# Prompt attention and sample attention as one stage of a decoder trunk on one core

## The chip, the cores and the metric

One core of one Trainium2 chip runs the whole program once. The metric is the device time of that core in microseconds (us). Each kernel was run several times; the profile is one further execution. TensorE (PE in rows), VectorE (DVE), ScalarE (ACT), GpSimd (POOL) and SyncE (SP) each run their own instructions in the order in which they were written, and semaphores tie them together.

## What is computed

The program is one inference step of a two-layer decoder: 512 prompt tokens and eight samples of eight new tokens each share all weights. The attention of layer 1 is where the change lies. It has eight heads. The queries and keys of a head are split in two halves of 64, each half gives its own map, and the output is the first map minus lambda times the second, times the values.

```
s   = concat(q . k for each segment) * scale + bias      # two maps c = 0, 1 per head
s   = where(dist >= 0, s, -inf)
pr  = softmax(s)
a   = pr[:, :, 0] - lam * pr[:, :, 1]
o   = a @ v
```

For the prompt the only segment is the prompt itself (512 by 512, causal, no past). A sample attends to 256 past tokens, whose keys and values are fetched by page from a cache, and to its own eight new ones. After attention come a norm per head and the output projection.

## The kernel before, in words

All matrices of this stage are float32 and lie with channels or tokens on the 128 partitions. A float32 matmul shows as two records of TensorE, a transpose as one.

`attention` (L2632) opens one outer stage with the tiles that both parts share (`Sampling`, L2582) and then runs two stages one after the other, with a barrier of all engines between them.

**Prompt** (`prompt_attention`, L2641). The work goes by 32 steps: eight heads, and in each four blocks of 128 queries, `qb` = 0 to 3 in that order. A step has a width of (qb + 1) * 128 keys. Per step TensorE computes two score maps (`score`, L2763; the two halves lie on different 64 rows of the array, each map in a PSUM bank of its own), VectorE adds the bias and takes the maximum (`read_scores`, L2809 and L2813), ScalarE takes the exponentials and their sums (`exponentiate`, L2864), VectorE makes the combined map (`mix_maps`, L2820 to L2827), TensorE turns it in blocks of 128 (`turn`, L2773), ScalarE copies it back (`keep_turned`, L2873), TensorE multiplies by the values (`combine`, L2783), and ScalarE keeps the output (`keep_output`, L2878). Each of these tiles has two buffers. The order on TensorE is written by hand: scores two steps ahead, the turn of this step, the combination of the step before. VectorE reads the scores one step ahead and then mixes this step's maps. GpSimd first copies the head's queries, keys and values into staging tiles (L2739 to L2741), two heads ahead; it then issues the gathers of the first four samples' pages (L2620). SyncE issues the two first bias tiles, then lambda's vectors, the page numbers, 16 small loads of the samples' bias (L2608), the stores of keys and values, and one further bias tile per head.

**Samples** (`sample_attention`, L2896). GpSimd blanks three tiles (L2940 to L2942), VectorE spreads the queries of the sample into a block-diagonal tile (`spread_queries`, L2956). Per sample TensorE computes the scores of all heads (8 matmuls against the past keys, L3027, 8 against the new ones, L3030), VectorE reads them (L2974 to L2979), ScalarE takes exponentials (L3006), VectorE scales (L2983 to L2989), TensorE turns three blocks (L3039, L3040) and combines with the values: 24 matmuls of 16 columns of weights (L3050, L3051). Scores of the next sample are issued before the turn of this one, and the combination comes one sample later. Pages of samples 4 to 7 are fetched by GpSimd when a buffer comes free. After four samples and at the end, eight small matmuls fold the two maps together (`fold_maps`, L3061), and ScalarE copies the result out.

Of the kernel before, what the change touches and what calls it, by code (L numbers as in the profile page):

```python
# [27 lines left out]
P = 128  # L28
D = 1024
# [2602 lines left out]
def attention(nc, dr, cst, qk, v, out):  # L2632

    with Stage(nc, "at") as st:
        lam = st.sb("lam", [P, 4])
        samples = Sampling(nc, dr, st)
        prompt_attention(nc, dr, cst, qk, v, out, lam, samples)
        sample_attention(nc, dr, cst, qk, v, out, lam, samples)


def prompt_attention(nc, dr, cst, qk, v, out, lam, samples):  # L2641

    NQB = TP // P

    def after(n, k, qb):
        return (n, k, qb + 1) if qb + 1 < NQB else (n + 1, 1 - k, 0)

    def before(n, k, qb):  # L2650
        return (n, k, qb - 1) if qb else (n - 1, 1 - k, NQB - 1)

    def early(m, least):

        return isinstance(m, int) and m < least

    def steps(eng, start, stride, end):

        def head(n, k):
            for qb in range(NQB):  # L2660
                here = (n, k, qb)
                static = isinstance(n, int)
                last = static and n == H - 1 and qb == NQB - 1
                stride(here, None if last else after(*here),
                       None if static and n == 0 and qb == 0 else before(*here))

        start(0, 0, 0)
        head(0, 0)
        head(1, 1)
        with eng.Fori(1, H // 2 - 1) as i:  # L2670
            for k in range(2):
                head(i * 2 + k, k)
        head(H - 2, 0)
        head(H - 1, 1)
        end(H - 1, 1, NQB - 1)

    with Stage(nc, "pa") as st:
        qs = st.sb("qs", [P, 2, TP])
        ks = st.sb("ks", [P, 2, TP])
        vs = st.sb("vs", [P, 2, NQB, P])  # L2680
# [5 lines left out]
        at_ = st.sb("at", [P, 2, TP])  # L2686
        s_ps = st.ps("s_ps", [P, 2, 2, 512])
        t_ps = st.ps("t_ps", [P, 2, 512])
        o_ps = st.ps("o_ps", [P, 2, 512])
        lv = st.sb("lv", [P, 4, CHD])  # L2690
        pr = st.sb("pr", [P, 2, CHD])
        s2 = st.sb("s2", [P, 2])
# [3 lines left out]
        bias_in = [st.sem(f"bias_in{k}") for k in range(2)]  # L2696
        staged = st.sem("staged")
        scored = st.sem("scored")
        sc_read = st.sem("sc_read")
# [6 lines left out]
        o_taken = st.sem("o_taken")  # L2706
        with st.block() as block:

            @block.sync
            def _(sp):  # L2710
                def load(i, k, first):
                    n = i * 2 + k
                    src = dr["bias_skew"][bass.ds(n if first else sp.snap(n), 1)]
                    if not first:
                        sp.wait_ge(sc_read, (n - 1) * NQB)
                    sp.dma_start(bias[:, k, :], src.rearrange("a p n -> p (a n)")).then_inc(bias_in[k], 16)

                for k in range(2):
                    load(0, k, True)
                sp.dma_start(lv[:], dr["c_lam"]).then_inc(lam_in, 16)  # L2720
# [6 lines left out]
                with sp.Fori(1, H // 2) as i:  # L2727
                    for k in range(2):
                        load(i, k, False)
                sp.wait_ge(samples.landed, 16 * samples.loads)  # L2730

            @block.gpsimd
            def _(pool):

                def stage(i, k, first):
                    n = i * 2 + k
                    if not first:
                        pool.wait_ge(o_ready, (n - 1) * NQB)
                    pool.tensor_copy(qs[:, k, :], qk[:, bass.ds(n, 1), 0:TP].rearrange("p a n -> p (a n)"))  # L2739
                    pool.tensor_copy(ks[:, k, :], qk[:, bass.ds(n + H, 1), 0:TP].rearrange("p a n -> p (a n)"))  # L2740
                    pool.tensor_copy(vs[:, k, :, :], v[:, 0:NQB, bass.ds(n * P, P)]).then_inc(staged, 1)  # L2741

                for k in range(2):
                    stage(0, k, True)
                pool.wait_ge(samples.rows_ready, 1)
                for n in range(samples.BUFS):
                    samples.fetch_keys(pool, n)
                    samples.fetch_values(pool, n)
                with pool.Fori(1, H // 2) as i:
                    for k in range(2):  # L2750
                        stage(i, k, False)

            @block.tensor
            def _(pe):
                def score(n, k, qb):
                    m = n * NQB + qb
                    if qb == 0:
                        pe.wait_ge(staged, n + 1)
                    if not early(m, 2):
                        pe.wait_ge(sc_read, m - 1)  # L2760
                    for c in range(2):
                        rows = slice(c * CHD, (c + 1) * CHD)
                        last = pe.matmul(s_ps[:, qb % 2, c, 0:(qb + 1) * P], qs[rows, k, qb * P:(qb + 1) * P],  # L2763
                                         ks[rows, k, 0:(qb + 1) * P], start=True, stop=True)
                    last.then_inc(scored, 1)

                def turn(n, k, qb):
                    m = n * NQB + qb
                    pe.wait_ge(a_ready, m + 1)
                    if not early(m, 2):  # L2770
                        pe.wait_ge(at_ready, m - 1)
                    for kb in range(qb + 1):
                        last = pe.transpose(t_ps[:, qb % 2, kb * P:(kb + 1) * P], a[:, qb % 2, kb * P:(kb + 1) * P],  # L2773
                                            cst["ident"])
                    last.then_inc(turned, 1)

                def combine(n, k, qb):
                    m = n * NQB + qb
                    pe.wait_ge(at_ready, m + 1)
                    if not early(m, 2):  # L2780
                        pe.wait_ge(o_taken, m - 1)
                    for kb in range(qb + 1):
                        last = pe.matmul(o_ps[:, qb % 2, 0:P], vs[:, k, kb, :], at_[:, qb % 2, kb * P:(kb + 1) * P],  # L2783
                                         start=(kb == 0), stop=(kb == qb))
# [607 lines left out]
```

## Time and profile before

| | us |
|---|---|
| median of 3 runs (4282.85 to 4286.47) | 4285.74 |
| the profiled execution | 4283.51 |
| its span, first to last instruction | 4281.4 |
| prompt stage in the span | 2350.5 to 2472.5 |
| sample stage in the span | 2472.5 to 2600.6 |
| TensorE busy over the whole span | 3868.6 (90%) |
| VectorE busy over the whole span | 2980.8 (70%) |
| mean granted clock of TensorE | 0.933 |

The profiled execution is 2.1 us longer than its span and 2.2 us under the median of the runs. Times of rows are counted from the span's first instruction. "Granted clock" is the share of TensorE's full 2.4 GHz that the chip gave it; 0.50 is 1.2 GHz. In a timeline, a row merges neighbouring instructions of one kind on an engine: its start, how long they took together, their count, and in square brackets how long the engine stood idle before them and what ended that.

### The profile page before, as it was taken

The numbers are of one execution on the slowest core, as the hardware profiler recorded it, in microseconds if no ns is written. First come the engines' busy times: TensorE is split into PE (matmuls) and PEld (weight loads), VectorE is DVE, ScalarE is ACT, GpSimd is POOL, SyncE is SP. The second block draws the span as 40 slices with busy tenths as digits, with TensorE's granted clock in tenths as the row PEclk, the third lists the DMA queues.
The fourth block names the chain that finished last, engine by engine and source line by source line (L and its number), as shares of the span: only waits on it lengthen the run. The fifth ranks groups of instructions, "written<-read, shape, count | busy, mean of one in ns | idle before, by whom it ended". The sixth has DMA issues, their size and how long they took to land. (4 is left out here: it accounts for less than half of the span.)

```text
span 4281.4 us, 59232 instructions
## 1 busy us (share of the span) xinstructions
PE 3868.6 (90%) x22235; PEld 3652.5 (85%) x22235; DVE 2980.8 (70%) x6134; ACT 1675.9 (39%) x3004; POOL 1532.7 (36%) x976
## 2 busy tenths in 40 slices
PE   5978699997999899999898688999998998999997
PEld 5966598997999899998895465989988998999997
DVE  7872336899888788887412823357998886888883
ACT  4531033342777333333311511323336774333332
POOL 1200133776333333332320211337773333333332
PEclk8985799999999999999998797999999999999998
DMA  2110124887888999997120321238877889999972
GB/s 100 40 33 23 59 79 139 281 287 229 305 307 314 348 355 356 355 354 246 50 74 27 139 79 40 74 121 270 283 255 276 315 300 343 355 355 355 356 267 77
DMA packets 407763, 922.96 MB, mean 216 GB/s; under 512 B 27288, under 2 KB 200152, under 8 KB 403129
## 3 DMA queue, kind: packets, MB, share of 16 engines
q1 hardware_dynamic: 310712, 566.85, 38.4%
q0 software_dynamic: 96768, 352.36, 23.4%
q8 instruction: 176, 2.88, 0.3%
q14 instruction: 107, 0.87, 0.1%
HBM read 799.55 MB, written 119.55 MB: 215 GB/s over the span
## 5 line engine op out<-in xcount | busy, mean ns | idle before, releaser
L199 PE MATMUL p1e_y_ps<-p1e_w,p1e_v_parts 128*128 128x416 f32 x3072 | 582.5, 352 | 16.0 <-DVE p1e_w L182 16.0
L199 PEld LDWEIGHTS p1e_y_ps<-p1e_w,p1e_v_parts 128*128 128x128 f32 x3072 | 576.7, 188 | 21.8 <-issue 16.3
L199 PE MATMUL p0e_y_ps<-p0e_w,p0e_v_parts 128*128 128x416 f32 x3072 | 581.9, 351 | 14.0 <-DVE p0e_w L182 14.0
L199 PEld LDWEIGHTS p0e_y_ps<-p0e_w,p0e_v_parts 128*128 128x128 f32 x3072 | 576.1, 188 | 19.8 <-issue 14.3
L199 PE MATMUL p0s_s_ps<-p_xn,p0s_u_parts 128*128 128x416 f32 x1824 | 352.9, 355 | 5.9 <-POOL p0s_u_parts L182 5.8
L199 PE MATMUL p1s_s_ps<-p_xn,p1s_u_parts 128*128 128x416 f32 x1824 | 352.1, 355 | 5.9 <-POOL p1s_u_parts L182 5.8
L199 PEld LDWEIGHTS p0s_s_ps<-p_xn,p0s_u_parts 128*128 128x128 f32 x1824 | 346.0, 191 | 9.2 <-POOL p0s_u_parts L182 7.2
L199 PEld LDWEIGHTS p1s_s_ps<-p_xn,p1s_u_parts 128*128 128x128 f32 x1824 | 345.4, 191 | 9.1 <-POOL p1s_u_parts L182 7.2
L2400 POOL DMA_INDIRECT p1e_fetched<-peer_v_dram,p_row_v x160 | 214.3, 1339 | 377.9 <-DVE p1e_total L2443 347.3
L2400 POOL DMA_INDIRECT p0e_fetched<-peer_v_dram,p_row_v x160 | 212.7, 1329 | 379.2 <-DVE p0e_total L2443 348.6
L199 PE MATMUL p1g_s_ps<-p_xn,p1g_u_parts 128*128 128x416 f32 x1248 | 249.5, 356 | 7.7 <-DVE p1g_u_parts L182 7.7
L199 PE MATMUL p0g_s_ps<-p_xn,p0g_u_parts 128*128 128x416 f32 x1248 | 249.9, 356 | 7.2 <-DVE p0g_u_parts L182 7.2
L199 PEld LDWEIGHTS p0g_s_ps<-p_xn,p0g_u_parts 128*128 128x128 f32 x1248 | 233.5, 191 | 8.4 <-DVE p0g_u_parts L182 7.6
L199 PEld LDWEIGHTS p1g_s_ps<-p_xn,p1g_u_parts 128*128 128x128 f32 x1248 | 232.4, 190 | 9.6 <-DVE p1g_u_parts L182 8.1
L182 POOL TENSOR_TENSOR p1s_u_parts<-p1s_ut,p1s_u_parts 128x1024 fp32r<-128x1024 f32 x76 | 184.9, 2434 | 104.4 <-ACT p1s_u_parts L177 103.7
L182 POOL TENSOR_TENSOR p0s_u_parts<-p0s_ut,p0s_u_parts 128x1024 fp32r<-128x1024 f32 x76 | 184.5, 2429 | 99.6 <-ACT p0s_u_parts L177 98.7
L2443 DVE SCALAR_TENSOR_TENSOR p0e_total<-p0e_fetched,p0e_row_w,p0e_total 128x1024 f32<-128x1024 f32 x160 | 204.8, 1280 | 3.9 <-issue 0.4
L2443 DVE SCALAR_TENSOR_TENSOR p1e_total<-p1e_fetched,p1e_row_w,p1e_total 128x1024 f32<-128x1024 f32 x160 | 204.7, 1279 | 3.5
L1705 POOL DMA_INDIRECT p1g_fetched<-peer_u_rows_dram,p_row_u x80 | 122.9, 1536 | 234.6 <-DVE p_row_s L1714 222.3
L1705 POOL DMA_INDIRECT p0g_fetched<-peer_u_rows_dram,p_row_u x80 | 123.4, 1542 | 231.6 <-DVE p_row_s L1714 219.5
L2255 ACT ACTIVATE p0v_grid<-p0g_gp 128x512 f32<-128x512 f32 x104 | 115.9, 1115 | 59.1 <-PE p0g_gp L2223 59.0
L2255 ACT ACTIVATE p1v_grid<-p1g_gp 128x512 f32<-128x512 f32 x104 | 115.8, 1113 | 58.3 <-PE p1g_gp L2223 58.2
(699 smaller groups left out, 8174.2 us busy)
## 6 DMA issues: line engine op xcount, KB each, us to landing
p0s_ut<-peer_ut_dram SPq DMA_DIRECT2D x76, 512.0 KB, 4.7
p1s_ut<-peer_ut_dram SPq DMA_DIRECT2D x76, 512.0 KB, 4.5
p0v_vt<-peer_v_dram SPq DMA_DIRECT2D x32, 1024.0 KB
p0v_grid<-peer_v_dram SPq DMA_DIRECT2D x32, 1024.0 KB
p1v_vt<-peer_v_dram SPq DMA_DIRECT2D x32, 1024.0 KB
p1v_grid<-peer_v_dram SPq DMA_DIRECT2D x32, 1024.0 KB, 15.4
p0g_ut<-peer_ut_dram SPq DMA_DIRECT2D x52, 512.0 KB, 10.8
gates<-p0v_grid SPq DMA_DIRECT2D x13, 2048.0 KB, 7.9
```

The costliest lines, as they stand in the source:

```text
L182: return eng.tensor_tensor(rest.bitcast(F32R), x, high, ALU.subtract)
L199: last = pe.matmul(out(a), weights(wp).bitcast(F32R), moving(xp, a).bitcast(F32R), start=start and m == 0, stop=stop and m == len(PRODUCTS ...
L1705: pool.indirect_dma_start(self.fetched[:, n % self.RING, :], None, self.src, bass.IndirectOffsetOnAxis(ap=self.rows[:, g:g + 1], axis=0))\
L2255: act.activation(grid[:, k, :, 4 * r:4 * r + 4].rearrange("p j w -> p w j"), gp[:, r % 2, :, :], ACT.Copy).then_inc(taken, 1)
L2400: pool.indirect_dma_start(fetched[:, g % RING, :], None, dr["peer_v_rows"], bass.IndirectOffsetOnAxis(ap=rows[:, g:g + 1], axis=0))\
L2443: dve.scalar_tensor_tensor(out=to, in0=fetched[:, g % RING, :], scalar=row_w[:, g:g + 1], in1=to, op0=ALU.mult, op1=ALU.add).then_inc(summ ...
```

## The change

The two inner stages become one. The 32 prompt steps are written out one by one, in the order `qb` = 0, 2, 1, 3 within each head. At eight of these steps, `AT`, a sample's scores follow the prompt's work of the step on TensorE; its turn follows two steps later and its combination three. VectorE and ScalarE take the sample's work at fixed places of the same steps. TensorE reads queries, keys and values where they lie, so that GpSimd's staging copies go. PSUM is cut anew: wide steps (`qb` 2, 3) have the two banks of `wide_ps`, narrow ones (`qb` 0, 1) share the one bank of `narrow_ps`, where the second map waits for the first (`map_scored`). The turned map, the output of a step, and the samples' scores and turn have one bank each, the samples' scores and turn the same one. SyncE's first loads come in another order: page numbers, the samples' bias and lambda's vectors ahead of the first bias tile. VectorE finds the page rows before it reads the first scores. Both folds come at the end, into `wide_ps`.

The removed lines are those of the two functions above; of the new `attention` this is the core (functions that only have new names and one buffer instead of two are left out, among them `mix_maps` and the sample's `x_exponentiate`, `x_keep_turned` and `x_keep_output`):

```diff
+    NQB = TP // P
+    STEPS = [(n, qb) for n in range(H) for qb in (0, 2, 1, 3)]
+    AT = (2, 6, 9, 13, 16, 20, 23, 27)
+    NK = NB * TS
+    QW = H * (P + 16)
+    GB = 4
...
+        wide_ps = st.ps("wide_ps", [P, 2, 512])
+        narrow_ps = st.ps("narrow_ps", [P, 2, 256])
+        t_ps = st.ps("t_ps", [P, 512])
+        o_ps = st.ps("o_ps", [P, 512])
+        x_ps = st.ps("x_ps", [P, 512])
+        x_o_ps = st.ps("x_o_ps", [P, D])
+        x_s_ps = x_ps[:, 0:PAST + NK]
+        x_t_ps = x_ps[:, 0:(NP + 1) * P].rearrange("p (n k) -> p n k", k=P)
...
+        def scores_of(m, c):
+            qb = STEPS[m][1]
+            return (wide_ps if qb >= 2 else narrow_ps)[:, c, 0:(qb + 1) * P]
...
                 samples.load_pages(sp)
                 samples.load_bias(sp)
+                sp.dma_start(lv[:], dr["c_lam"]).then_inc(lam_in, 16)
+                load(0)
+                load(1)
...
+                pool.wait_ge(samples.rows_ready, 1)
+                for n in range(BUFS):
+                    samples.fetch_keys(pool, n)
+                    samples.fetch_values(pool, n)
                 for b in range(BUFS, NB):
+                    pool.wait_ge(x_scored, b - BUFS + 1)
                     samples.fetch_keys(pool, b)
+                    pool.wait_ge(x_o_ready, b - BUFS + 1)
                     samples.fetch_values(pool, b)
...
+                def score(m):
+                    n, qb = STEPS[m]
+                    if m >= 2:
+                        pe.wait_ge(sc_read, m - 1)
+                    for c in range(2):
+                        rows = slice(c * CHD, (c + 1) * CHD)
+                        if c and qb < 2:
+                            pe.wait_ge(map_scored, sum(z < 2 for _, z in STEPS[:m + 1]))
+                        last = pe.matmul(scores_of(m, c), qk[rows, n, qb * P:(qb + 1) * P],
+                                         qk[rows, n + H, 0:(qb + 1) * P], start=True, stop=True)
+                        if c == 0 and qb < 2:
+                            last.then_inc(map_scored, 1)
+                    last.then_inc(scored, 1)
...
+                def x_score(b):
+                    pe.wait_ge(qd_ready, b + 1)
+                    pe.wait_ge(samples.k_in[b % BUFS], 16 * NP * (b // BUFS + 1))
+                    if b:
+                        pe.wait_ge(x_at_ready, b)
...
+                def x_turn(b):
+                    pe.wait_ge(x_a_ready, b + 1)
...
+                def x_combine(b):
+                    pe.wait_ge(x_at_ready, b + 1)
+                    pe.wait_ge(samples.v_in[b % BUFS], 16 * NP * (b // BUFS + 1))
+                    if b >= GB:
+                        pe.wait_ge(x_o_kept, b - GB + 1)
...
+                def fold_maps(n):
+                    pe.wait_ge(x_o_kept, (n + 1) * GB)
...
+                score(0)
+                score(1)
+                for m in range(len(STEPS)):
+                    if m + 2 < len(STEPS):
+                        score(m + 2)
+                    turn(m)
+                    if m:
+                        combine(m - 1)
+                    if m - 2 in AT:
+                        x_turn(AT.index(m - 2))
+                    if m - 3 in AT:
+                        x_combine(AT.index(m - 3))
+                    if m in AT:
+                        x_score(AT.index(m))
+                combine(len(STEPS) - 1)
+                pe.wait_ge(fold_ready, 1)
+                pe.wait_ge(sc_read, len(STEPS))
+                fold_maps(0)
+                fold_maps(1)
...
+                def x_read(b):
+                    dve.wait_ge(x_scored, b + 1)
+                    dve.scalar_tensor_tensor(out=x_sc[:, 0:PAST], in0=x_s_ps[:, 0:PAST], scalar=CHD ** -0.5,
+                                             in1=bpast[:, 0:PAST], op0=ALU.mult, op1=ALU.add)
+                    dve.scalar_tensor_tensor(out=x_sc[:, PAST:], in0=x_s_ps[:, PAST:PAST + NK], scalar=CHD ** -0.5,
+                                             in1=bnew[:, b * NK:(b + 1) * NK], op0=ALU.mult, op1=ALU.add)
+                    dve.drain()
...
+                    if b + 2 < NB:
+                        spread_queries(b + 2)
...
+                def x_scale(b):
+                    dve.wait_ge(x_exped, b + 1)
+                    dve.reciprocal(x_sm[:], x_sm[:])
+                    dve.drain()
+                    dve.tensor_scalar(x_sm[:], x_sm[:], lam[:, 2:3], None, ALU.mult)
...
+                dve.wait_ge(samples.landed, 16 * samples.loads)
+                samples.find_rows(dve, cst["part"])
+                read_scores(0)
...
+                for m in range(len(STEPS)):
+                    if m + 1 < len(STEPS):
+                        read_scores(m + 1)
+                    mix_maps(m)
+                    dve.drain()
+                    if m - 2 in AT:
+                        x_scale(AT.index(m - 2))
+                    if m - 1 in AT:
+                        x_read(AT.index(m - 1))
...
+                for m in range(len(STEPS)):
+                    if m + 1 < len(STEPS):
+                        exponentiate(m + 1)
+                    keep_turned(m)
+                    if m:
+                        keep_output(m - 1)
+                    if m - 2 in AT:
+                        x_keep_turned(AT.index(m - 2))
+                    if m - 1 in AT:
+                        x_exponentiate(AT.index(m - 1))
+                    if m - 4 in AT:
+                        x_keep_output(AT.index(m - 4))
+                keep_output(len(STEPS) - 1)
+                for n in range(2):
+                    keep_folded(n)
...
```

## Rows read from the trace of the kernel before

**Rows 1.** Windows of both stages; length, busy time of PE, PEld, DVE, ACT, POOL, clock, DMA share, GB/s.

```profile
2350.50:2472.50 122.00, 77.44 (x368) 52.98 (x368) 94.24 (x233) 59.84 (x194) 29.94 (x40) 0.70 0.34 127
2472.50:2600.60 128.10, 118.30 (x696) 76.08 (x696) 17.27 (x66) 18.22 (x42) 19.36 (x19) 0.85 0.20 66
2370.00:2463.00 93.00, 64.49 (x318) 44.55 (x318) 78.71 (x193) 50.14 (x168) 18.67 (x26) 0.75 0.29 109
2484.00:2564.00 80.00, 80.00 (x534) 56.45 (x534) 15.45 (x57) 13.59 (x34) 15.08 (x16) 1.00 0.32 106
2572.00:2596.00 24.00, 23.42 (x94) 8.42 (x92) 0.00 (x0) 1.56 (x2) 0.00 (x0) 0.50 0.00 1
```

**Rows 2.** Timeline, VectorE, one prompt head: start us, duration us, instruction, [idle before].

```profile
2421.48 1.29 DVE L2809 SCALAR_TENSOR_TENSOR pa_sc<-pa_s_ps,pa_bias 128x512 f32<-128x512 f32 x2 [0.17 <-issue]
...
2435.07 1.29 DVE L2809 SCALAR_TENSOR_TENSOR pa_sc<-pa_s_ps,pa_bias 128x512 f32<-128x512 f32 x2 [0.17 <-issue]
```

**Rows 3.** Timeline, TensorE, the same prompt head.

```profile
2425.53 0.90 PE L2773 MATMUL pa_t_ps<-ident,pa_a 128*128 128x128 f32 x3 [3.08 <-DVE pa_a L2827]
...
2426.22 1.06 PE L2783 MATMUL pa_o_ps<-pa_at,pa_vs 128*128 128x128 f32 x4
...
2427.22 1.23 PE L2763 MATMUL pa_s_ps<-pa_ks,pa_qs 64*128 64x256 f32 x4
...
2430.50 0.92 PE L2763 MATMUL pa_s_ps<-pa_ks,pa_qs 64*128 64x384 f32 x4
...
2431.52 1.06 PE L2783 MATMUL pa_o_ps<-pa_at,pa_vs 128*128 128x128 f32 x8
...
2432.51 1.13 PE L2763 MATMUL pa_s_ps<-pa_ks,pa_qs 64*128 64x512 f32 x4
```

**Rows 4.** Timeline, TensorE, one sample in the sample stage.

```profile
2496.14 0.61 PE L3050 MATMUL sa_o_ps<-at_vc,sa_at 128*16 128x128 f32 x4
...
2503.00 3.72 PE L3027 MATMUL sa_s_ps<-at_kt,sa_qd 128*128 128x256 f32 x16
...
2506.56 1.89 PE L3030 MATMUL sa_s_ps<-qk,sa_qd 128*128 128x64 f32 x16
...
2508.29 0.39 PE L3039 MATMUL sa_t_ps<-ident,sa_a 128*128 128x128 f32 x2
```

**Rows 5.** Timeline, VectorE, one sample in the sample stage.

```profile
2485.15 0.43 DVE L2974 SCALAR_TENSOR_TENSOR sa_sc<-sa_s_ps,at_bpast 128x256 f32<-128x256 f32 x1 [6.45 <-PE sa_s_ps L3030]
...
2486.19 0.39 DVE L2956 COPY sa_qd<-qk 64x64 f32<-64x64 f32 x2
...
2486.99 0.16 DVE L2983 RECIPROCAL sa_sm<-sa_sm 128x1 f32<-128x1 f32 x1 [0.42 <-ACT sa_sc L3006]
...
2487.52 0.39 DVE L2989 TENSOR_SCALAR sa_a<-sa_sc,sa_sm 128x320 f32<-128x320 f32 x1
```

**Rows 6.** Timeline, TensorE, the last sample and the last fold.

```profile
2570.51 0.69 PE L3039 MATMUL sa_t_ps<-ident,sa_a 128*128 128x128 f32 x2 [2.74 <-DVE sa_a L2989]
...
2584.85 1.03 PE L3050 MATMUL sa_o_ps<-at_vc,sa_at 128*16 128x128 f32 x4
...
2586.35 1.03 PE L3050 MATMUL sa_o_ps<-at_vc,sa_at 128*16 128x128 f32 x4
...
2596.53 3.62 PE L3061 MATMUL sa_f_ps<-sa_fold,sa_osb 128*128 128x32 f32 x16 [1.11 <-ACT sa_osb L2997]
```

**Rows 7.** Timeline, start of the prompt stage, and the first scores of the sample stage.

```profile
2352.31 5.39 SPq L2608 DMA_DIRECT2D at_bpast<-bias_rows  x16
...
2353.28 0.49 DVE L2809 SCALAR_TENSOR_TENSOR pa_sc<-pa_s_ps,pa_bias 128x128 f32<-128x128 f32 x2 [3.63 <-DMA pa_bias<-bias_rows]
...
2358.94 0.17 DVE L2612 CAST at_pagef<-at_pages 128x16 f32<-128x16 int32 x1 [3.93 <-DMA at_bpast<-bias_rows]
...
2478.01 5.37 PE L3027 MATMUL sa_s_ps<-at_kt,sa_qd 128*128 128x256 f32 x16 [6.32 <-DVE sa_qd L2956]
```

**Rows 8.** The tile of the samples' keys: time of its gathers.

```profile
DMA to landing us min/median/max: 4.3/9.9/15.5
```

More of the change, by code:

```diff
@@ L2632, in attention @@
 def attention(nc, dr, cst, qk, v, out):
+    NQB = TP // P
[4 more added lines that the diff above has]
+    GB = 4
     with Stage(nc, "at") as st:
+        samples = Sampling(nc, dr, st)
+        NP, BUFS = samples.NP, samples.BUFS
+        kt, vc, bpast = samples.kt, samples.vc, samples.bpast
         lam = st.sb("lam", [P, 4])
[L2636 to L2680, printed above, removed]
+        lv = st.sb("lv", [P, 4, CHD])
+        pr = st.sb("pr", [P, 2, CHD])
+        s2 = st.sb("s2", [P, 2])
         bias = st.sb("bias", [P, 2, TP])
@@ L2695, in prompt_attention @@
         lam_exped = st.sem("lam_exped")
-        bias_in = [st.sem(f"bias_in{k}") for k in range(2)]
-        staged = st.sem("staged")
         scored = st.sem("scored")
+        map_scored = st.sem("map_scored")
         sc_read = st.sem("sc_read")
@@ L2726, in _ @@
                 store(sp, dr, dr["out_v"][0:NB * TS, TP // P, :], v[0:NB * TS, TP // P, :])
-                with sp.Fori(1, H // 2) as i:
-                    for k in range(2):
-                        load(i, k, False)
+                for n in range(2, H):
+                    load(n)
                 sp.wait_ge(samples.landed, 16 * samples.loads)
[L2732 to L2784, printed above, removed]
-                    last.then_inc(o_ready, 1)
-                def start(n, k, qb):
-                    score(n, k, qb)
-                    score(*after(n, k, qb))
-                def stride(here, nxt, prev):
-                    if nxt and not (isinstance(nxt[0], int) and nxt[0] == H - 1 and nxt[2] == NQB - 1):
-                        score(*after(*nxt))
-                    turn(*here)
-                    if prev:
-                        combine(*prev)
-                steps(pe, start, stride, combine)
@@ L2949, in _, with read_scores @@
             @block.vector
             def _(dve):
+                def read_scores(m):
+                    n, qb = STEPS[m]
+                    w, z = (qb + 1) * P, m % 2
+                    if m % NQB == 0:
+                        dve.wait_ge(bias_in[n % 2], 16 * (n // 2 + 1))
+                    dve.wait_ge(scored, m + 1)
+                    for c in range(2):
+                        last = dve.scalar_tensor_tensor(out=sc[:, z, c, 0:w], in0=scores_of(m, c), scalar=CHD ** -0.5,
+                                                        in1=bias[:, n % 2, TP - w:TP], op0=ALU.mult, op1=ALU.add)
+                    last.then_inc(sc_read, 1)
+                    dve.drain()
+                    dve.tensor_reduce(mx[:, z, :], sc[:, z, :, 0:w], AX, ALU.max, negate=True).then_inc(mx_ready, 1)
@@ L2951, in spread_queries @@
                 def spread_queries(b):
                     if b >= 2:
[L2953 removed]
+                        dve.wait_ge(x_scored, b - 1)
                     for c in range(2):
```

359 lines of the change are left out of this document (133 added, 226 removed).

## The prediction

> **What bounds the kernel now.** I read the windows of the two stages first [rows 1]. The prompt stage takes 122.0 us; VectorE is busy for 94.2 of them and TensorE for 77.4, at a mean clock of 0.70. The sample stage takes 128.1 us; TensorE is busy for 118.3 of them and VectorE for 17.3. So the first stage waits for VectorE and the second for TensorE, and laying one over the other looks worth a lot. The question is what the order of the queues leaves of it.
>
> The timeline of VectorE in one prompt head comes next [rows 2]. From one read of scores of width 512 to the same one of the next head are 2435.07 - 2421.48 = 13.6 us; four steps, so 3.4 us each, with the engine hardly idle (0.17 us ahead of this read). Less the idle pieces, I use 3.3 us of VectorE per step.
>
> TensorE's rows of that head [rows 3] show the same work at either level of its clock: eight records of a combination in 1.06 us, and four in 1.06 us. Two records make one block of 128 keys, so a block costs 0.265 us at 2.4 GHz and 0.53 at 1.2. Before the turn of three blocks TensorE stood idle 3.08 us, for VectorE. The window of the inner prompt stage has a mean clock of 0.75 [rows 1]: it is at the low level half the time, since it falls in such gaps and comes back in the dense parts.
>
> Last, one sample [rows 4, 5, 6]. At full clock its combination runs from 2496.14 to 2503.00, 6.9 us, and its scores from 2503.00 to the turn at 2508.29, 5.3 us. The last sample is different: TensorE stood idle 2.74 us before its turn, and then two groups of its combination start 1.50 us apart (2584.85, 2586.35), 12.0 us for eight, and the granted clock reads 0.50 through 24 us in which TensorE is busy for 23.4.
>
> **The change part by part.** *Start.* 17 small loads now stand ahead of the first bias tile. Sixteen take 5.39 us to issue [rows 7]; with the page numbers and lambda's vectors, some 0.4 each by the same row (0.34), the bias tile is issued about 6.3 us after the stage's start, at 2356.8. Before, it was issued at 2350.5 and its data released VectorE at 2353.28, 2.8 later; so the first read is at 2359.6. Before, VectorE read once at 2353.28, stood still until 2358.94, then found the page rows and went on; now its first read (1.0 us) comes after that wait. Lambda's small work, the blank tiles' filling and the spreading of two samples' queries (twice 0.39, [rows 5]) follow, an estimated 3 us from the like of 0.16 to 0.39 each, so the steps begin at 2363.6. The copies of GpSimd go: each head's were done two heads ahead, so VectorE and TensorE didn't wait for them after the first, and I count nothing for them. The three steps before the first sample's scores take 3.3 each; with TensorE's turn and combination of the third those scores begin at about 2376 and, at the low clock at which the sample stage's first ones began too, end at about 2384. The barrier and the blanking between the stages (TensorE's gap of 6.32 us, [rows 7]) go, but they are in the total below.
>
> *TensorE's part of a prompt step*, mean of four widths: scores 0.65 us (the 512-wide pair takes 1.13 and the 384-wide 0.92, so 0.21 per 128 keys, less some 0.17 of pipeline), turn 0.43, combination 2.5 blocks, 0.66: 1.75 at full clock. At the low one: 1.3 (a 256-wide pair takes 1.23), 0.75 and 1.3, so 3.35 [rows 3].
>
> *The shared bank.* A narrow step's second map now waits for the first. No row shows that wait. Below it costs nothing extra (a wait can't gain); above, the pair's streaming is done twice, 0.21 us for width 128 and 0.42 for 256, plus a handoff between queues of some 0.2: up to 0.6. I take 0.4 for 16 steps, nearer the top since nothing overlaps then, which is 0.2 per mean step: 2.0 us at full clock, 3.5 at low.
>
> *A sample's cycle.* Count from the end of its scores. TensorE goes on with the next prompt step at once, as VectorE has worked one step ahead under the scores. But VectorE reads scores only one step ahead, so after that step TensorE must wait for a chain: handoff 0.2, the sample's read, maximum and spreading, 2485.15 to 2486.58, 1.5 with its drain, one step 3.3; the turn of that step; then the sample's scaling, 2486.99 to 2487.91 [rows 5], 1.1 with its drain, one more step 3.3, handoffs 0.2: 9.6 us until the turn of the third step. At full clock TensorE has a prompt step (2.0), two more pairs of scores (0.85 each with their wait), one turn and combination (1.1) and the sample's turn (0.5) to do in it, 5.3 us, and idles in two gaps of some 2.2 us, one before each turn. Then it turns and combines (1.1) and comes to the sample's combination (6.9), and then to the next sample's scores (5.3), with one more prompt step (2.0) between where two entries of `AT` lie four apart. At full clock that is 22.9 or 24.9 us; the seven distances are four of four and three of three, 168.3 us. The tail is 9.6 + 1.1 + 6.9, the last step's blocks 3.3, two folds of 1.8 (half of the fold in [rows 6], which is at the low clock), and 0.8 of copies: 25.3. End at 2384 + 168.3 + 25.3 = 2577.6, against 2600.6 before: 23 us gained.
>
> At the low clock the turn and combination cost 2.0, the sample's combination 12.0, the extra step 3.5, and the scores, during which the clock comes back as it did in the first scores of the sample stage (16 records in 5.37 us against 3.72, [rows 4, 7]), 7.7, or 6.1 after an extra prompt step: 31.3 or 33.2, in all 226.7; the tail is 36.6 (with 7.2 for the folds and 5.0 for the last step). End at 2647.3: 46.7 us lost. So each of the eight combinations that runs at the low clock costs 69.7 / 8 = 8.7 us.
>
> *How many are low?* The clock fell after the one gap of 2.74 us in the last sample, and in every head of the prompt stage; each sample now has two gaps of some 2.2 us close together just before its combination. It came back in dense prompt work, and never in the 24 us of combination at 0.50 [rows 1, 6]. Some samples will get it back in the 4 us of dense work between and after the gaps. I take five of eight low: -23.0 + 5 * 8.7 = +20.5 us.
>
> The Trainium skill (TensorE: Matmul & The Clock Gate, Part 1) says that the default state is throttled and that sustained activity releases it. The combination's row disagrees: TensorE was busy 23.4 of 24 us and stayed at 1.2 GHz. By the page the clock would come back inside each combination and the sum would be near the full-clock one; the measured row decides here, and the page's case is a rival.
>
> *Sum.* The profiled execution took 4283.5 us, 2.2 under the median of the runs. 4283.5 + 20.5 = 4304; on the scale of the median 4306.
>
> **The rivals.**
>
> *The clock holds or comes back* (none to two low). Price: -23 to -5.6 us, 4263 to 4280. For it: from 2484 to 2564 the clock read 1.00, through combinations and scores alike [rows 1], and prompt heads regain it within a few us of dense work. It decides from fewer than three low combinations. Against: the two gaps. Beside this stands the page named above.
>
> *Every combination low* (seven or eight): +38 to +46.7, 4324 to 4332. For it: the gap lies just ahead of the combination each time, and the combination doesn't bring the clock back. Against: dense work in between, and where the samples fall against the steps varies.
>
> *TensorE never waits for the chain*, the overlap that the busy times promise: from 2376, eight times 12.6 and 29 steps of 2.0 at full clock and 5 for the folds end at 2540, -61 us, 4225. It needs VectorE further ahead than one step; the semaphores of the two buffers don't allow that.
>
> *Gathers come late.* They take 9.9 us and up to 15.5 [rows 8], and four samples are fetched anew. The next fetch is issued three samples, some 90 us, ahead of its use, so I give it little; four waits of 10 would add 40 to the forecast: 4346.
>
> **How the numbers follow.** A difference under 0.2%, 8.6 us, can't be told from none here. Chances by the number of low combinations: none 0.12, one 0.09, two 0.07 (the rival of the full clock, 0.28); three 0.08, four 0.11, five 0.15, six 0.11 (the forecast, 0.45); seven or eight 0.14; the ideal overlap 0.07; late gathers 0.06. None, one and the ideal overlap are faster by over 0.2%: 0.28. Two (-5.6) and three (+3.1) are the same: 0.15. The rest is slower, 0.57. The range goes from none low, 4262, to nearly all low, 4328; it leaves out the ideal overlap, late gathers and the last of eight, under 0.2. The bank's bounds (0 to 0.6 us for 16 steps, about half of them in gaps) move the sum by 3 us at most and lie within it. The forecast's own range is 4288 to 4315.
>
> **What would show it.** Right: TensorE idle twice, some 2 us each, between a sample's scores and its combination, ended by VectorE's map; combinations 12 us long with a granted clock of 0.50 after such gaps, in five of eight; scores of a new sample at most 25 us (clock full) or 33 us (low) after the last one's; the stage's first read near 2359.6; no wait for gathers. Wrong: a mean clock above 0.9 in the stage or combinations of 6.9 us throughout (then the first rival); no gap of TensorE before the turns (then VectorE's 3.3 us per step is too high or it works further ahead); narrow steps with a wait above 0.6 us; a stage that ends before 2578 or after 2647.

## The result and the profile after

The changed kernel takes 4261.0 us (median of 5 runs, 4259.0 to 4269.0), the kernel before 4285.7 (median of 5, 4278.4 to 4286.5). The ratio is 0.9954 with a 95% interval of 0.9937 to 0.9971: 12 to 27 us faster. 4306 had been forecast, with a range from 4262: the sign was wrong, and the time lies 1 us below the range.

Counted from the first instruction of attention to the end of its last copy, the profile before has 250.1 us (2350.5 to 2600.6) and the one after 232.2 (2352.5 to 2584.6), so 17.9 less. The rest of the span is 4031.3 before and 4026.1 after; over all profiles of this study that rest lies between 4021 and 4039 us, though nothing in it differs. So the stage's 17.9 us are put down to the change, and the other 5 us of the profiles are no more than that scatter. Experiments are read by the stage. The stage has a scatter of its own: the same order of work gave 230.2 to 235.1 us in three profiles (one of them with two matmuls more), and another order, further down, 209.7 and 220.0.

Windows of the profile after: the whole stage, then the eight sample combinations one by one (length; busy time and count of PE, PEld, DVE, ACT, POOL; granted clock; DMA share; GB/s).

```profile
2352.40:2584.70 232.30, 192.81 (x1064) 123.50 (x1064) 110.00 (x299) 77.27 (x236) 34.55 (x35) 0.86 0.29 104
2394.40:2401.30 6.90, 6.90 (x50) 3.32 (x49) 2.87 (x7) 2.05 (x6) 0.00 (x0) 1.00 0.51 204
2417.80:2424.80 7.00, 7.00 (x50) 3.39 (x49) 2.91 (x7) 2.10 (x6) 0.00 (x0) 1.00 0.15 37
2440.20:2448.10 7.90, 7.90 (x51) 3.66 (x50) 1.12 (x3) 1.25 (x5) 0.00 (x0) 0.87 0.00 1
2464.50:2471.40 6.90, 6.90 (x50) 3.32 (x49) 1.60 (x5) 1.37 (x5) 0.00 (x0) 1.00 0.00 0
2487.80:2495.80 8.00, 8.00 (x50) 3.65 (x50) 1.01 (x5) 1.47 (x5) 0.00 (x0) 0.86 0.00 0
2514.80:2522.90 8.10, 8.10 (x50) 3.68 (x49) 1.05 (x5) 1.47 (x5) 0.00 (x0) 0.84 0.00 0
2539.10:2547.10 8.00, 8.00 (x51) 3.69 (x52) 1.05 (x2) 1.04 (x5) 0.00 (x0) 0.86 0.00 0
2565.30:2577.40 12.10, 12.10 (x50) 4.53 (x50) 0.12 (x1) 0.28 (x1) 0.00 (x0) 0.50 0.00 0
```

Set against the windows of before [rows 1], the one stage has TensorE busy for 192.8 of 232.3 us at a clock of 0.86, where the two had 77.4 and 118.3 in 250. Three of the eight combinations have a clock of 1.00 and take 6.9 us. Four have 0.84 to 0.87: they began at 1.2 GHz and the clock rose inside them, 2.1 to 2.6 us after their start, at a cost of some 1.0 us each. Only the last reads 0.50 and takes 12.1.

Timeline of the profile after: VectorE's first read, TensorE through the first sample's chain, and the start of the third and the last combination.

```profile
2361.42 0.49 DVE L2848 SCALAR_TENSOR_TENSOR at_sc<-at_narrow_ps,at_bias 128x128 f32<-128x128 f32 x2 [1.10 <-DMA at_bias<-bias_rows]
...
2384.61 0.92 PE L2752 MATMUL at_wide_ps<-qk 64*128 64x384 f32 x4
...
2386.49 1.45 PE L2752 MATMUL at_narrow_ps<-qk 64*128 64x256 f32 x4
...
2389.28 0.33 PE L2764 MATMUL at_t_ps<-ident,at_a 128*128 128x128 f32 x1 [1.34 <-DVE at_a L2865]
...
2393.69 0.55 PE L2764 MATMUL at_t_ps<-ident,at_a 128*128 128x128 f32 x3 [1.41 <-DVE at_a L2865]
...
2394.39 0.61 PE L2806 MATMUL at_x_o_ps<-at_vc,at_x_turned_sb 128*16 128x128 f32 x4
...
2401.26 1.03 PE L2752 MATMUL at_narrow_ps<-qk 64*128 64x128 f32 x4
...
2438.61 1.65 PE L2773 MATMUL at_o_ps<-at_turned_sb,att_v 128*128 128x128 f32 x8
...
2440.19 1.04 PE L2806 MATMUL at_x_o_ps<-at_vc,at_x_turned_sb 128*16 128x128 f32 x4
...
2442.84 0.61 PE L2806 MATMUL at_x_o_ps<-at_vc,at_x_turned_sb 128*16 128x128 f32 x4
...
2563.40 0.69 PE L2764 MATMUL at_t_ps<-ident,at_a 128*128 128x128 f32 x2 [3.34 <-DVE at_a L2865]
...
2565.30 1.04 PE L2806 MATMUL at_x_o_ps<-at_vc,at_x_turned_sb 128*16 128x128 f32 x4
```

The sample's scores end at 2384.6. After one prompt step TensorE idles 1.34 us, after the next 1.41, each time for VectorE's map (L2865), and the combination begins at 2394.39. These are the two gaps of the forecast, at 1.4 us and not 2.2. The 256-wide narrow pair of scores takes 1.45 us. At 2438.61 eight records of a prompt combination take 1.65 us instead of 1.06: the clock has fallen. The sample's combination at 2440.19 begins with four records in 1.04, and at 2442.84 four take 0.61: it is back. At 2563.40, after 3.34 us of idling, it is low again, and this time the combination behind it gets nothing back.

### The profile page after: what moved, and what is told of

It is laid out like the page before. It is cut to its first block and busy times, and to the rows that moved or that the text cites. A ratio compares the mean times of both kernels' runs of the same rounds, so it can differ in the third digit from the quotient of the medians.

```text
span 4258.3 us, 58998 instructions
## 1 busy us (share of the span) xinstructions
PE 3866.2 (91%) x22235; PEld 3647.9 (86%) x22235; DVE 2974.0 (70%) x6134; ACT 1675.5 (39%) x3004; POOL 1516.7 (36%) x952
## 5 line engine op out<-in xcount | busy, mean ns | idle before, releaser
L1705 POOL DMA_INDIRECT p1g_fetched<-peer_u_rows_dram,p_row_u x80 | 123.5, 1544 | 232.3 <-DVE p_row_s L1714 220.3
```

Of the source, the lines that this page charges most:

```text
L1705: pool.indirect_dma_start(self.fetched[:, n % self.RING, :], None, self.src, bass.IndirectOffsetOnAxis(ap=self.rows[:, g:g + 1], axis=0))\
```

## The experiments

Theory B is my prediction's: a combination that begins at the low clock stays there. Theory A: its matmuls, with 16 columns of weights, don't raise the clock, but wide work beside them does, and the prompt steps supply it. Theory C: it comes back by itself after a few us. In what was expected, stages are in us from the stage's first to its last instruction.

**The same kernel again.** No edit.

> The changed kernel once more. Its profile had a stage of 232.2 us (2352.46 to 2584.63), four combinations that began at 1.2 GHz and took 7.9 to 8.1 us instead of 6.9, and one, the last, of 12.1. If the clock's fall depends on where the gaps happen to fall, the number and the place of the low combinations differ here, and the stage by up to some 5 us. If it is fixed by the order of the work, the same five samples are low and the stage is within 1 us.

The stage took 230.2 us. Windows of the stage, and of the sixth, seventh and eighth combination:

```profile
2357.00:2587.30 230.30, 194.38 (x1064) 125.74 (x1064) 109.91 (x299) 77.25 (x236) 34.99 (x35) 0.85 0.29 104
2516.80:2523.80 7.00, 7.00 (x50) 3.41 (x50) 1.30 (x5) 1.62 (x6) 0.00 (x0) 1.00 0.00 0
2540.30:2552.40 12.10, 12.10 (x51) 4.51 (x50) 0.75 (x1) 1.04 (x5) 0.00 (x0) 0.50 0.00 0
2573.10:2580.70 7.60, 7.60 (x50) 3.49 (x49) 0.16 (x1) 0.28 (x1) 0.00 (x0) 0.90 0.00 0
```

Again one combination of 12.1 us, but the seventh; the eighth got the clock back (7.6). So which one stays low is not fixed by the order of the work: of the two readings in the expectation, the first holds. From the end of the scores of the seventh sample to those of the eighth, with that combination between, are 32.8 us; the forecast had 33.2 for a low cycle. The total, one run of 4265.7, is 17 us under the median before on this chip (4283.0).

**Gaps filled.** In the order of TensorE, ahead of the turn of the second and third step after a sample's scores:

```diff
+                    if m - 2 in AT:
+                        fill(x_mx_ready, AT.index(m - 2), 1)
+                    if m - 3 in AT:
+                        fill(x_at_ready, AT.index(m - 3), 1)
                     turn(m)
```

`fill` waits for that semaphore and issues one matmul of `ident` and 512 columns of `qk` into `x_ps`, which is free then.

> One extra 128x512 matmul (results not used) goes into each of the two gaps between a sample's scores and its combination, ahead of the waits for VectorE's map. If the idle gaps are what lowers the clock, the clock stays full in nearly all of the stage, all combinations take 6.9 us, and the stage is 5 to 12 us shorter than 232.2 (4 times 1.0, once 5.1, and the prompt work at the low clock). If the low clock has another cause, the extra matmuls (0.85 us each, 13.6 in all, in gaps of some 1.4) change nothing in it, and the stage is the same or up to 5 us longer.

Windows of the stage, and of its one stretch at the low clock past the start:

```profile
2351.80:2575.40 223.60, 197.92 (x1096) 124.29 (x1096) 110.05 (x299) 77.17 (x236) 34.32 (x35) 0.91 0.30 108
2507.30:2513.90 6.60, 6.13 (x18) 3.53 (x19) 5.32 (x14) 2.39 (x10) 0.00 (x0) 0.50 0.00 1
```

The stage took 223.5 us, 6.7 to 8.7 less than the two profiles of the changed kernel, and all eight combinations 6.9. Past the start the clock fell once, where it had fallen five and seven times. In total 0.9926 of before (0.9909 to 0.9942). That interval overlaps the changed kernel's, but all four runs (4245 to 4255) lie below the changed kernel's five and its repeat (4259 to 4269). So sixteen more matmuls make the kernel shorter. They take the idling away and add wide work at once; this run doesn't tell the two apart.

**Wide matmuls in the last combination.**

```diff
                     for n in range(H):
+                        if b == NB - 1 and n in (2, 3):
+                            pe.matmul(x_ps[:, 0:512], cst["ident"], qk[:, 0, 0:512], start=True, stop=True)
```

> Two 128x512 matmuls with all 128 columns of weights (results not used) stand ahead of the third and fourth head of the last sample's combination alone. Theory A, that a combination with 16 columns of weights cannot bring the clock back by itself but any wide work beside it does: the clock reads 1.00 for the last third or half, and the combination with the two takes 9 to 12 us. Theory B, my prediction's, that a combination which begins low stays low: 12.1 plus twice 1.7, 15.5 us, clock 0.50 throughout. The rest of the stage as in the changed kernel.

It says nothing on its question. In this run the last combination began at 2573.9 and the clock rose at 2575.3, before the first of the two; the seventh, without them, was the one that stayed low (12.1 us). The stage took 235.1 us.

**A longer chain on VectorE.** Four more maxima behind each sample's read of scores:

```diff
+                    for _ in range(4):
+                        dve.tensor_reduce(x_mx[:], x_sc[:], AX, ALU.max, negate=True)
+                        dve.drain()
                     dve.tensor_reduce(x_mx[:], x_sc[:], AX, ALU.max, negate=True).then_inc(x_mx_ready, 1)
```

> Four more maxima (about 0.5 us each with drain 0.6, 2.3 us in all) follow each sample's read of scores on VectorE. If the chain on VectorE sets the time between a sample's scores and its combination, the stage gets 8 times 2.3, 18 us, longer, and the gaps of TensorE grow by as much. Theory A adds some us for more combinations that begin low: 250 to 258 us in all. Theory B makes nearly all combinations 12 us: 280 us or more. If TensorE alone set the time, the stage would stay at 232.

Windows of the stage, the fourth and the last combination:

```profile
2359.00:2613.20 254.20, 204.57 (x1064) 133.98 (x1064) 125.53 (x331) 78.10 (x236) 34.31 (x35) 0.80 0.27 95
2482.90:2490.60 7.70, 7.70 (x50) 3.57 (x49) 0.84 (x2) 1.25 (x5) 0.00 (x0) 0.89 0.00 0
2589.60:2601.70 12.10, 12.10 (x50) 4.53 (x50) 0.10 (x1) 0.28 (x1) 0.00 (x0) 0.50 0.00 0
```

The stage is 254.1 us, 22 to 24 more than the changed kernel's, with a total of 4289.2 in one run, slower than before. Two things follow. The chain from a sample's scores over VectorE does set the time, as forecast. And although the clock now fell once in every sample, again only one combination stayed low throughout; the others took 6.9 to 7.7. Longer gaps went with one more or three more falls than in the changed kernel's two profiles (eight against seven and five), not with more combinations that stayed low; this is one run.

**The prompt alone.** All the samples' work on TensorE, VectorE and ScalarE is left out (and with it the samples' attention), and the gathers of samples 4 to 7; 32 prompt steps, start and folds stay.

> The samples' scores, turns, combinations and their VectorE and ScalarE work are left out, with the fetch of samples 4 to 7; the written-out prompt steps, the start and the folds (of blank tiles) stay. If VectorE sets the prompt's pace at 3.3 us per step as before, the stage is 11 (start to the first step) + 32 times 3.3 + 6 = 122 us, as the prompt stage was (122.0 with its end). If written-out steps, the shared bank or the missing copies change the pace, it is 115 or less, or 128 or more.

```profile
2339.60:2469.70 130.10, 93.52 (x400) 60.76 (x400) 94.00 (x239) 61.08 (x196) 19.38 (x19) 0.72 0.32 120
```

The stage is 130.0 us, over the 122 expected and past the 128 from which on the expectation would read a changed pace. Against the prompt stage before (122.0) the 8 us are three parts of about the same size. From the start to the first 512-wide read of VectorE are 2.7 us more. Over the seven heads that follow, those reads lie 98.1 us apart in all, against 95.3: six of the seven distances are 13.6 to 14.1, one is 15.2, where VectorE waited for TensorE. The end with the folds takes 2.6 more. The samples therefore add 232.2 - 130.0 = 102 us to the prompt, and a sample's own work on TensorE is 6.9 + 5.4 + 0.5 = 12.8, eight times 102. In sum they cost as much as if none of their work on TensorE were hidden. This doesn't say which of it is: combinations at the low clock and new gaps are in the 102 too, and with the orders below the samples add 80 to 96. Before, the samples' stage cost 128; of that its start went, and the cost of the last two combinations at 1.2 GHz (24.1 us together, 13.8 at full clock) is down to one such and four that cost 1.0 each.

**Orders of TensorE.** Three kernels move lines only. The first puts a sample's combination ahead of the turn of its step:

```diff
                         score(m + 2)
+                    if m - 3 in AT:
+                        x_combine(AT.index(m - 3))
                     turn(m)
...
-                    if m - 3 in AT:
-                        x_combine(AT.index(m - 3))
```

> On TensorE a sample's combination stands ahead of the turn of its step instead of behind it, so it needn't wait for VectorE's map. If the second gap is set by VectorE's chain, it goes: 8 times 1.2 to 1.4 us, the stage 218 to 223 us instead of 230 to 232. If the wait only moves to the copy of the sample's turn, the stage stays at 228 or more.

The second does the same with `x_score` (`if m in AT`).

> On TensorE a sample's scores stand ahead of the turn and combination of their step, so that these (about 1.1 us) run while VectorE reads the scores. If the chain begins at the scores' end, the first gap of 1.3 us shrinks by 1.1 and the stage is 6 to 10 us shorter than 230 to 232. If VectorE is late in its prompt work at that point, the gap only moves ahead of the turn, and the stage is within 3 us.

The third does both.

> Both reorderings. If each takes one gap, the sum is 15 to 20 us and the clock is full nearly throughout, for another 5: stage 208 to 215 us, total some 4240 to 4245. If the two gaps are one chain that only comes out elsewhere, the gain is that of the larger one alone, stage near 221.

| | stage, us | total against before (95%) |
|---|---|---|
| changed kernel | 232.2, 230.2 | 0.9954 (0.9937 to 0.9971) |
| combination first | 219.1 | 0.9888 (0.9855 to 0.9922) |
| scores first | 226.1 | 0.9934 (0.9913 to 0.9955) |
| both | 209.7 | 0.9911 (0.9878 to 0.9945) |

TensorE with both, through the second sample's scores and combination:

```profile
2406.39 0.39 PE L2764 MATMUL at_t_ps<-ident,at_a 128*128 128x128 f32 x2
...
2411.46 0.33 PE L2764 MATMUL at_t_ps<-ident,at_a 128*128 128x128 f32 x1 [0.75 <-DVE at_a L2865]
...
2414.00 3.72 PE L2783 MATMUL at_x_ps<-at_kt,at_qd 128*128 128x256 f32 x16
...
2419.39 0.61 PE L2806 MATMUL at_x_o_ps<-at_vc,at_x_turned_sb 128*16 128x128 f32 x4
```

One gap of 0.75 us is left of two of 1.4, and no gap stands between the prompt's scores and the sample's work. Combination first saves 11 to 13 us of the stage, scores first 4 to 6 (6 to 10 were expected), both together 20 to 22 here. It would be wrong to read from this that the two gains add: the repeat below has 220.0 us for both, the stage of combination first, and the totals don't show the 9 us either. What differs is the clock. After its first rise it was low for 31 us with combination first and in the repeat, and for 10 us in this profile. So the second reordering isn't shown to add anything to the first.

**Idling on purpose.** GpSimd writes twelve times to an unused tile when a sample's turn has been copied, and TensorE waits for that ahead of the combination, behind all prompt work of the step (GpSimd's fetches for samples 4 to 7 are issued around these writes). Of the edit this is the line on TensorE:

```diff
                     pe.wait_ge(samples.v_in[b % BUFS], 16 * NP * (b // BUFS + 1))
+                    pe.wait_ge(idled, b + 1)
```

> TensorE waits before each sample's combination for twelve small GpSimd writes to an unused tile (about 7 us from the moment the sample's turn is copied, so some 4 us of idling). Nothing but the combination's 16-column matmuls runs after that idling. Theory A (such matmuls alone don't bring the clock back; in the changed kernel it was the prompt work beside them that did): all or nearly all of the eight take 10.5 to 12.1 us, the stage 290 us or more. Theory C (a combination brings the clock back itself after a few us): they take 7.5 to 9, the stage 260 to 275.

Windows of the stage and of the first, fifth and last combination:

```profile
2355.60:2703.80 348.20, 242.95 (x1064) 144.10 (x1064) 110.88 (x299) 77.28 (x236) 85.09 (x131) 0.66 0.19 69
2411.40:2423.40 12.00, 11.96 (x48) 4.43 (x48) 0.00 (x0) 0.00 (x0) 0.00 (x0) 0.50 0.00 1
2571.50:2583.60 12.10, 12.10 (x49) 4.51 (x49) 0.00 (x0) 0.00 (x0) 0.00 (x0) 0.50 0.00 0
2680.20:2692.30 12.10, 12.10 (x49) 4.53 (x50) 0.00 (x0) 0.00 (x0) 0.00 (x0) 0.50 0.00 0
```

TensorE idled longer than planned (13.7 us the first time), so the stage, 348.1 us, isn't to be read. The combinations are: all eight took 12.0 to 12.1 us, at 0.50, with TensorE busy from end to end. Nothing in any of them raised the clock in 12 us. For a combination that begins after such idling, theory C is out.

**Idling and two wide matmuls.** The same, with the lines of the wide matmuls above for `n in (1, 2)` in each combination.

> The same idling, and in each combination two 128x512 matmuls with 128 columns of weights (results not used) ahead of the second and third head, 1.7 us each at 1.2 GHz. Theory A: within them or just after the clock comes back, and the combination with both takes 9 to 12 us; without the two it would be 6 to 9. Theory B (what begins low stays low): 12 + 3.4 = 15.5 us each. Theory C: about 10.

Timeline of TensorE, the start of the first combination:

```profile
2411.59 1.01 PE L2817 MATMUL at_x_o_ps<-at_vc,at_x_turned_sb 128*16 128x128 f32 x4 [13.93 <-POOL at_idle_sb L2744]
...
2413.07 2.07 PE L2813 MATMUL at_x_ps<-qk,ident 128*128 128x512 f32 x2
...
2415.07 1.04 PE L2817 MATMUL at_x_o_ps<-at_vc,at_x_turned_sb 128*16 128x128 f32 x4
...
2416.58 1.86 PE L2813 MATMUL at_x_ps<-qk,ident 128*128 128x512 f32 x2
...
2418.37 0.61 PE L2817 MATMUL at_x_o_ps<-at_vc,at_x_turned_sb 128*16 128x128 f32 x4
...
2419.23 0.61 PE L2817 MATMUL at_x_o_ps<-at_vc,at_x_turned_sb 128*16 128x128 f32 x4
```

It begins at 1.2 GHz like the others (four records in 1.01 us), the two wide ones take 2.07 and 1.86 us with their start, and right behind them four records take 0.61 us, full clock. The six heads that are left take 5.2 us in every one of the eight samples, where they took 9.0 without the wide ones. In six of the eight the second wide one already ran at full clock (1.12 to 1.13 us). The whole first combination is 12.0 us, the wide ones included, the others 10.6 to 11.5. So theory B is out: what begins low doesn't stay low with such work beside it. It is what theory A says, but the wide ones differ from the combination's matmuls in two ways, 128 columns of weights instead of 16 and 512 moving columns instead of 128, and no run separates these.

**A shorter chain and an earlier start.** On top of both reorderings, VectorE spreads the next queries later, and the bias comes first again:

```diff
-                    if b + 2 < NB:
-                        spread_queries(b + 2)
...
                         x_scale(AT.index(m - 2))
+                    if m - 3 in AT and AT.index(m - 3) + 2 < NB:
+                        spread_queries(AT.index(m - 3) + 2)
```

```diff
+                load(0)
+                load(1)
+                sp.dma_start(lv[:], dr["c_lam"]).then_inc(lam_in, 16)
                 samples.load_pages(sp)
                 samples.load_bias(sp)
-                sp.dma_start(lv[:], dr["c_lam"]).then_inc(lam_in, 16)
-                load(0)
-                load(1)
```

and `read_scores(0)` stands ahead of VectorE's wait for `samples.landed`.

> Both reorderings of TensorE, and besides: the queries of a later sample are spread on VectorE three steps after the scores, under the combination, instead of in the chain; the bias tiles and lambda's vectors are issued first again and the first scores are read before the wait for the page numbers. The chain gets 0.4 us shorter per sample, 8 times up to 0.4 = 3 us, and the start 1 to 2 us: stage 204 to 207 us against 209.7. If the gap is not VectorE's after the reorderings, only the start gains: 208.

> Both reorderings once more, on the chip that e10 runs on: stage 208 to 212 us as before, 20 to 22 us under the changed kernel's, total 38 to 45 us under the kernel before. It gave 4247 in total where the reordering of the combination alone gave 4240, with a stage 9 us shorter; if that was scatter outside the stage, the two agree here with the stages.

The shorter chain has a stage of 209.3 us (204 to 207 expected): the first sample's scores end 31.9 us after the stage's start and not 33.2, the rest of the gain isn't seen. Both reorderings again gave 220.0 instead of 209.7 (208 to 212 expected). This time the last combination stayed low (12.1 us instead of 8.4), and after its first rise the clock was low for 31 us instead of 10. In total they stand at 0.9890 (0.9873 to 0.9906) and 0.9908 (0.9890 to 0.9925). Both beat the changed kernel, by intervals that don't touch its own; between them and the combination-first order the totals don't decide.

The two profiles of this one order also limit theory A. Windows inside the last combination, first profile (two lines) and repeat (one):

```profile
2545.40:2548.60 3.20, 3.20 (x15) 1.24 (x14) 2.56 (x8) 1.52 (x4) 0.00 (x0) 0.50 0.00 0
2548.80:2553.60 4.80, 4.80 (x35) 2.25 (x34) 1.01 (x2) 0.00 (x0) 0.00 (x0) 1.00 0.00 0
2552.80:2564.70 11.90, 11.90 (x49) 4.35 (x47) 3.78 (x9) 1.52 (x4) 0.00 (x0) 0.50 0.00 0
```

In the first profile the clock fell 0.1 us after this combination had begun (2545.17) and was back 3.4 us later, with nothing on TensorE between but the combination's own matmuls. The same happened in the seventh combination of the shorter chain (fall at 2531.0, back at 2534.4). In the repeat, and in the last combination of the combination-first order, the clock fell within 0.5 us of the combination's start and stayed low to its end. So the combination alone brought the clock back in two of these four, and in none of the eight after the long idling. No run shows what separates them.

## Why the prediction was wrong

*Start.* The first read was forecast 9.1 us after the stage's start and came at 2361.42, 9.0 after. Right.

*The shared bank.* Taken at 0.4 us per narrow step, with 0.6 as the upper bound. A 128-wide pair takes 1.03 us and a 256-wide one 1.45 at full clock; by the rule of 0.21 per 128 keys they would be 0.50 and 0.71, so 0.53 and 0.74. The term was mis-sized: beyond the second streaming each costs 0.32 us, where a handoff of 0.2 had been counted, and the larger width lies over the bound of 0.6, one of the forecast's own signs of being wrong. For 16 steps that is 4 us of TensorE more than forecast, part of it in what would have been gaps.

*The chain.* 9.6 us forecast from a sample's scores to the turn of the third step; measured 9.1, 8.7, 8.4, 8.4, 9.2, 9.5, 9.4 and 9.4. The path was right, and lengthening it moved the stage. Its length was up to 1.2 us too high, and TensorE's prompt steps took longer, so the gaps in it were 1.2 to 1.4 us in the first four samples and not 2.2. In the last four, one of the two was 2.4 to 3.3 us and the other 0.4 to 0.8.

*The cycles.* At full clock 22.9 or 24.9 us; measured 21.6 to 26.7, in sum 169.4 for the seven, against 168.3. That the sums meet is in part luck: four of these combinations lost 1.0 us each to the clock, which the full-clock sum doesn't have, and the gaps were smaller. A cycle with its combination low throughout was put at 33.2; the one measured took 32.8.

*How many combinations are low.* This is the step that failed: "I take five of eight low: -23.0 + 5 * 8.7 = +20.5 us." One was, in each of the two profiles of the changed kernel. By the forecast's own line one of eight gives -23.0 + 8.7 = -14.3 us; the stage moved by -17.9. Here the low one was the last: the stretch behind the last scores took 30.5 us, 5.2 over the full-clock 25.3, where a low one had been put at 36.6, mainly because the clock was back in time for the folds (3.7 us and not 7.2). The reading behind the five was that a combination never brings the clock back, from 24 us at 0.50 [rows 6]. After long idling that held in eight of eight. But those 24 us had no other work in them. In the merged stage prompt work at the low clock stands directly ahead of each combination, and there the clock came back 2.1 to 2.6 us after the combination's start in four of five cases that began low. I had the half of this that speaks for slower and gave the other half to a rival. The reading was too strong even for the combination alone, which brought the clock back in two profiles of later orders.

*The page of the Trainium skill* (TensorE: Matmul & The Clock Gate, Part 1: activity releases the throttle) was set against that row, and the row decided. As far as it goes the row was read rightly, and the last combination of the changed kernel disagrees with the page in the same way: TensorE was busy for 12.1 of 12.1 us and stayed at 0.50. Yet the outcome was the page's case, near the full-clock sum.

*The rival that came true* was the clock that holds or comes back (none to two low), 4263 to 4280 us, at 0.28. The stage fits it; the total lies 2 us under its lower end with the scatter outside the stage.

*Open.* Why just the one combination stayed low isn't settled. Prompt work at 1.2 GHz alone doesn't decide it: 1.9 us of it ran ahead of the eighth too. The traces show a pattern. Windows around the fall of the clock, ahead of the third combination (which got it back) and of the eighth (which didn't):

```profile
2437.60:2438.80 1.20, 0.35 (x3) 0.36 (x4) 1.02 (x4) 1.14 (x4) 0.00 (x0) 1.00 0.00 0
2439.00:2442.20 3.20, 3.20 (x16) 1.91 (x15) 2.16 (x6) 1.34 (x6) 0.00 (x0) 0.50 0.00 0
2560.10:2561.70 1.60, 0.00 (x0) 0.00 (x0) 1.51 (x3) 0.54 (x2) 0.00 (x0) 1.00 0.00 0
2561.80:2563.40 1.60, 0.00 (x1) 0.00 (x1) 1.38 (x5) 1.22 (x3) 0.00 (x0) 0.50 0.00 0
```

Ahead of the third, the clock fell when TensorE was at work again; ahead of the eighth, in the middle of the gap, with 1.6 us of idling still to come. In the two profiles of the changed kernel and the one with wide matmuls in the last combination, the three combinations that stayed low had 1.4 to 1.6 us of idling left when the clock fell, and the nine that got a low clock back inside themselves had at most 0.6. This is a pattern and not a test, and in the scores-first order one got it back after 2.3 us.

## What to carry to other kernels

Merging a stage bound by TensorE with one bound by VectorE can hide little when each queue runs only one step ahead of the other: here the samples still added 102 us to the prompt alone, as much as their own work on TensorE. When two queues wait for each other, put the work that needs nothing new ahead of the one that waits; here two moved lines were worth another 11 to 13 us of the stage. Repeat the profile before adding up gains: one order gave 209.7 and 220.0. Read what a slow row ran beside before applying its clock to a new order: a stretch of one kind of work tells at most what that work does alone.

## What the hardware did that I had not expected

A combination of matmuls with 16 columns of weights, 12 us long and busy from end to end, left TensorE's clock at 0.50 in eight of eight trials after long idling. With two 128x512 matmuls with 128 columns among them it came to 1.00, in eight of eight. The same combination alone brought the clock back in two of four cases in which the clock had fallen within 0.5 us of its start. And sixteen matmuls whose results nobody uses shortened the stage by 7 to 9 us: placed in TensorE's gaps, they left one fall of the clock past the start where there had been five and seven.
